# Attention of the sampled tokens and the merge of the branches as one stage

**Profile.** How to read it: one execution, slowest core, us unless ns; L and a number is a source line. 1 busy time by engine, 2 the same in 40 slices (tenths; PEclk the granted TensorE clock), 3 DMA queues, 4 the chain that set the end, 5 groups by cost and what they waited for, 6 DMA issues and landing times. The chain is left out here.

```text
span 2968.0 us, 45562 instructions
## 1 busy us (share of the span) xinstructions
PE 2817.2 (95%) x16342; PEld 2723.3 (92%) x16342; DVE 1688.1 (57%) x2688; ACT 1145.7 (39%) x2032; POOL 407.9 (14%) x570
## 2 busy tenths in 40 slices
PE   7999998999999968989969999999999979999997
PEld 7999997888888858989969999999999979999997
DVE  6111115666666646545567788778877754453443
ACT  6000003444444433234345455454555444343332
POOL 1555001111111102320000000000111110010101
PEclk9999998999999969999979999999999989999999
DMA  6777213333333255452435443544344436444342
GB/s 245 257 261 254 72 63 104 94 91 91 91 91 93 81 179 191 163 206 93 154 147 210 154 175 125 216 149 176 126 176 157 167 113 196 148 153 148 132 148 81
DMA packets 225842, 443.05 MB, mean 149 GB/s; under 512 B 23168, under 2 KB 179392, under 8 KB 211648
## 3 DMA queue, kind: packets, MB, share of 16 engines
q1 hardware_dynamic: 219408, 395.63, 39.0%
q0 software_dynamic: 6336, 46.14, 4.2%
HBM read 321.38 MB, written 121.48 MB: 149 GB/s over the span
## 5 line engine op out<-in xcount | busy, mean ns | idle before, releaser
L328 PE MATMUL bank<-x_hi_ffn,pair_hi_ffn 128*128 128x346 f32 (+1 forms) x1848 | 596.2, 323 | 9.6 <-DVE x_lo_ffn L315 5.1
L329 PE MATMUL bank<-x_hi_ffn,pair_lo_ffn 128*128 128x346 f32 (+1 forms) x1848 | 596.0, 322 | 0.0
L330 PE MATMUL bank<-x_lo_ffn,pair_hi_ffn 128*128 128x346 f32 (+1 forms) x1848 | 595.3, 322 | 0.0
L137 PE MATMUL bank<-h_hi_sb,w_hi_sb 128*128 128x416 f32 x1400 | 503.1, 359 | 17.3 <-DVE h_lo_sb L568 11.7
L139 PE MATMUL bank<-h_lo_sb,w_hi_sb 128*128 128x416 f32 x1400 | 493.3, 352 | 0.0
L138 PE MATMUL bank<-h_hi_sb,w_lo_sb 128*128 128x416 f32 x1400 | 492.2, 352 | 0.0
L257 ACT ACTIVATE pair_hi_ffn<-pair_raw 128x512 fp32r<-128x512 f32 x448 | 280.6, 627 | 272.7 <-PE bank L330 272.4
L328 PEld LDWEIGHTS bank<-x_hi_ffn,pair_hi_ffn 128*128 128x128 f32 x1848 | 350.8, 190 | 12.2 <-DVE x_lo_ffn L315 6.3
L261 DVE TENSOR_TENSOR pair_lo_ffn<-pair_raw,pair_hi_ffn 128x512 fp32r<-128x512 f32 x448 | 307.0, 689 | 81.0 <-ACT pair_hi_ffn L257 67.3
L329 PEld LDWEIGHTS bank<-x_hi_ffn,pair_lo_ffn 128*128 128x128 f32 x1848 | 349.6, 189 | 0.0
L330 PEld LDWEIGHTS bank<-x_lo_ffn,pair_hi_ffn 128*128 128x128 f32 x1848 | 349.4, 189 | 0.0
(11 more groups left out here) (284 smaller groups left out, 4242.5 us busy)
## 6 DMA issues: line engine op xcount, KB each, us to landing
pair_raw<-w_ffn_sums SPq DMA_DIRECT2D x64, 1024.0 KB, 6.7
pair_raw<-w_ffn_in SPq DMA_DIRECT2D x64, 768.0 KB, 4.5
z<-z_stage_sb SPq DMA_DIRECT2D x175, 208.0 KB, 1.9
w_raw_out<-w_ffn_out SPq DMA_DIRECT2D x60, 512.0 KB, 3.3
src_raw_out<-act SPq DMA_DIRECT2D x55, 416.0 KB, 4.3
x_pre<-w_ffn_in POOLq DMA_DIRECT2D x22, 1024.0 KB, 5.7
w_ffn_sums<-x_pre POOLq DMA_DIRECT2D x22, 1024.0 KB, 4.4
w_raw_sb<-w_in SPq DMA_DIRECT2D x35, 512.0 KB, 4.0
```

Source lines behind the costliest of these rows:

```text
L137: pe.matmul(out, w_hi, x_hi, start=first, stop=False)
L328: pe.matmul(out, w_hi, x_hi, start=k == 0 and q < 4, stop=False, skip_group_check=True)
L329: pe.matmul(out, w_lo, x_hi, start=False, stop=False, skip_group_check=True)
L330: last = pe.matmul(out, w_hi, x_lo, start=False, stop=k == 3, skip_group_check=True)
```

**Old kernel.**

| | us |
|---|---|
| median of 3 runs (2970.45 to 2974.2) | 2971.69 |
| the profiled execution | 2969.94 |
| its span in the profile | 2968.0 |
| TensorE matmul busy | 2817.2 (95%) |
| VectorE busy | 1688.1 (57%) |
| ScalarE busy | 1145.7 (39%) |
| GpSimd busy | 407.9 (14%) |
| mean granted TensorE clock | 0.973 of full |

**Reference program.**

```python
def token_mixers(h, S0, kbuf, vbuf, ...):
    z = h @ w_in                      # 1024 columns in, split into the parts below
    q_a, k_a, v_a, r_a, g_a, q_b, k_b, v_b, gate_a, gate_b = _split(z, IN_SPLITS)
    log_a = log_sigmoid(r_a @ w_gate_up + b_gate) / 16
    o_a, S_new = gla_recurrence(q_a, k_a, v_a, log_a, S0)        # 4 heads, 64 x 128 state
    o_a = rmsnorm(o_a, gla_norm) * silu(g_a)
    o_b = sink_attention(q_b, k_all, v_all, rel, valid, sinks)   # window 128, 8 heads of 64
    merged = sigmoid(gate_a) * (o_a @ w_branch_a) + sigmoid(gate_b) * (o_b @ w_branch_b)
    return merged @ w_out, S_new, k_new, v_new
```

**Change tried.**

`sample_phase` and `merge_phase` become `sample_merge_phase`. Its small products are cut into groups (logits and values, scores, within, outputs, four state updates, turned probabilities, sum of squares, window output), and TensorE issues merge steps 0 to 3 between them; ScalarE and VectorE get an order to match. The operations of each group are those of before, but the state updates use one PSUM bank four times instead of four banks at once, and the two bank pairs of the first eight merge steps alternate (four pairs after that). The gates have three buffers instead of two, and are multiplied in place. The DRAM to DRAM copies of the caches are issued at the end of the merge.

The small inputs of the sampled tokens (`SampleInputs`) are loaded during the last window of the prompt's attention. The weight tiles 0 and 1 of the prompt's attention are loaded at the last tile of the stage before it, and of its eight constants two are loaded ahead of z, the other six from ScalarE's queue. The split of the merge's weight tile 1 moves from the end of the prompt's attention into the merged stage. The diff below leaves out the allocation of tiles and the bodies of the groups.

```diff
@@ -503,6 +506,11 @@
                 def body(n, pair, slot):
+                    if isinstance(n, int) and n == N_MIX - 1:
+
+                        sp.wait_ge(ws.lo_ready.sem, ws.lo_ready.count(N_MIX))
+                        for first in range(2):
+                            ws.prefetch(sp, dram["w_in"][N_MIX + first], first)
...
         @block.sync
         def _(sp):
-            for tile, src in loads:
-                sp.dma_start(tile[:], src).then_inc(S["att_const_in"].sem, 16)
+            for tile, src in first_loads:
+                sp.dma_start(tile[:], src).then_inc(S["att_first_in"].sem, 16)
 
...
+                if not more:
+                    inputs.load(sp)
...
-            ws.load(sp, 0, 0, 0)
-            ws.load(sp, 1, 0, 1)
...
+            for tile, src in loads:
+                act.dma_start(tile[:], src).then_inc(S["att_const_in"].sem, 16)
...
-            ws.split_hi(act, NWIN + 1, NWIN // 2, 1)
...
-            ws.split_lo(dve, NWIN + 1, NWIN // 2, 1)
...
+                if isinstance(i, int) and i == 0:
+                    pe.wait_ge(S["zeroed"].sem, S["zeroed"].count(9))
...
-            pe.wait_ge(S["att_const_in"].sem, S["att_const_in"].count(16 * len(loads)))
-            pe.wait_ge(S["zeroed"].sem, S["zeroed"].count(9))
+            pe.wait_ge(S["att_first_in"].sem, S["att_first_in"].count(16 * len(first_loads)))
             each_pair_ahead(pe, NWIN, body)
...
+    STEPS = [(n, b) for b in range(NB) for n in range(2)] + [(n, b) for n in range(2, NT) for b in range(NB)]
+    EARLY = 6
+    GATES = 3
...
+        dram, tokens = self.pg.dram, slice(SEQ, T)
+        z = dram["z"]
+        return [(self.gla[:], z[0:13, :, tokens].rearrange("t p c -> p t c")), (self.swa[:], z[13:19, :, tokens].rearrange("t p c -> p t c")),
+                (self.keep[:], dram["sample_keep"]), (self.causal[:], dram["sample_causal"]), (self.own_rows[:], dram["sample_rows"]),
+                (self.minus_sink[:], dram["sample_sinks"])]
+
+    LOADS = 6
+
+    def load(self, sp):
+        for tile, src in self.loads():
+            sp.dma_start(tile, src).then_inc(self.pg["smp_in"].sem, 16)
+
+
...
+            sp.dma_start(k_cache[:], dram["k_cacheT"]).then_inc(S["k_cache_in"].sem, 16)
+            sp.dma_start(bias[:], dram["sample_bias"]).then_inc(S["k_cache_in"].sem, 16)
+            load_o(0)
             for tile, src in late_loads:
                 sp.dma_start(tile, src).then_inc(S["smp_late_in"].sem, 16)
-            load_branches(pg, sp, o_raw, 0)
             sp.dma_start(rstd[:], dram["rstd1"]).then_inc(S["rstd1_in"].sem, 16)
-            load_branches(pg, sp, o_raw, 1)
-
-            for dst, src in out:
-                sp.dma_start(dst, src).then_inc(S["smp_out"].sem, 16)
+            load_gates(0)
+            load_o(1)
+            load_gates(1)
+            load_gates(2)
+            out_copies = [(dram["swa_k_sample"][:, 0:WIN - SLEN], dram["k_cache"][:, SLEN:]),
...
                 sp.dma_start(dram[name][:, WIN - SLEN:], kv_tok[0:NS, i]).then_inc(S["smp_out"].sem, 16)
+                    sp.wait_ge(S["o_out_ready"].sem, S["o_out_ready"].count(1))
+                    sp.dma_start(o_all[0:4, :, SEQ:T].rearrange("t p c -> p t c"), o_out[:]).then_inc(S["smp_o_stored"].sem, 16)
+                    sp.wait_ge(S["o_win_ready"].sem, S["o_win_ready"].count(1))
+                    sp.dma_start(o_all[4:8, :, SEQ:T].rearrange("t p c -> p t c"), o_win[:].rearrange("p t s c -> p t (s c)")
+                                 ).then_inc(S["smp_o_stored"].sem, 16)
+                    sp.wait_ge(S["u_read"].sem, S["u_read"].count(4))
+                    for t in range(2):
+                        sp.dma_start(dram["gla_state_sample"][:, 2 * t:2 * t + 2].rearrange("s h d v -> (h d) s v"), state_out[:, t]
+                                     ).then_inc(S["smp_out"].sem, 16)
+                    sp.wait_ge(S["smp_o_stored"].sem, S["smp_o_stored"].count(32))
+                    load_o(4)
+                if i + GATES < len(STEPS):
+                    load_gates(i + GATES)
+                if b == 1 and n + 2 < NT:
+                    ws.load(sp, n + 2, n // 2 + 1, n % 2)
+            for dst, src in out_copies:
+                sp.dma_start(dst, src).then_inc(S["smp_out"].sem, 16)
+            for i in range(len(STEPS) - 2, len(STEPS)):
+                store(i)
+            for slot in range(2):
+                sp.wait_ge(stored[slot].sem, stored[slot].count(NT * NB // 2 * 16))
+            sp.wait_ge(S["smp_out"].sem, S["smp_out"].count(16 * (2 + 2 + len(out_copies))))
 
...
+        @block.scalar
+        def _(act):
+            copy = lambda out, in_: nc.scalar.activation(out, in_, ACT.Copy)
+            flat = sq[:].rearrange("p h c -> p (h c)")
+
+            def high(b):
+                act.wait_ge(o_in[b % 2].sem, o_in[b % 2].count(16 * (b // 2 + 1)))
+                if b == 3:
+                    act.wait_ge(S["u_read"].sem, S["u_read"].count(4))
+                    act.wait_ge(S["o_out_ready"].sem, S["o_out_ready"].count(1))
+                if b == 4:
+                    act.wait_ge(S["smp_out"].sem, S["smp_out"].count(16 * 4))
+                for i in range(PAIRS):
+                    k = slice(2 * i, 2 * i + 2)
...
+            decay_logits()
+            turned_values()
+            ws.split_hi(act, 1, 0, 1, used=0)
+            decay_exps()
+            high(0)
+            probabilities()
+            sigmoid(0)
+            high(1)
+            square()
+            sigmoid(1)
+            high(2)
+            root()
+            sigmoid(2)
+            window_out()
+            sigmoid(3)
+            for i, (n, b) in enumerate(STEPS):
+                if i > 3:
+                    sigmoid(i)
+                if n == 0 and 2 <= b < NB - 1:
+                    high(b + 1)
+                if b == NB - 1 and n + 2 < NT:
+                    ws.split_hi(act, n + 2, n // 2 + 1, n % 2, used=done_with(n))
...
+            decays()
+            ws.split_lo(dve, 1, 0, 1)
+            decayed()
+            maximum()
+            low(0)
+            scale(0)
+            masked()
+            normalise()
+            gated(0)
+            states(0)
+            low(1)
+            gated(1)
+            turned_probabilities()
+            states(1)
+            low(2)
+            gla_out()
+            gated(2)
+            states(2)
+            gated(3)
+            states(3)
+            for i, (n, b) in enumerate(STEPS):
+                if i > 3:
+                    gated(i)
+                if n == 0 and 2 <= b < NB - 1:
+                    low(b + 1)
+                if b == NB - 1 and n + 2 < NT:
+                    ws.split_lo(dve, n + 2, n // 2 + 1, n % 2)
...
-            for i, (n, b) in enumerate(STEPS):
+            mm = nc.tensor.matmul
+
+            def products(i):
+                n, b = STEPS[i]
                 if b == 0:
                     pe.wait_ge(ws.hi_ready.sem, ws.hi_ready.count(n + 1))
                     pe.wait_ge(ws.lo_ready.sem, ws.lo_ready.count(n + 1))
-                if i >= 4:
-                    pe.wait_ge(S["parts_ready"].sem, S["parts_ready"].count(i - 3))
+                if (e := used_before(i)) is not None:
+                    pe.wait_ge(S["parts_ready"].sem, S["parts_ready"].count(e + 1))
                 for branch in range(2):
                     for k in range(4):
                         kk = 4 * branch + k
                         if n == 0 and kk % 2 == 0:
                             pe.wait_ge(S["o_lo_ready"].sem, S["o_lo_ready"].count(PAIRS * b + kk // 2 + 1))
-                        last = pg.split_matmul(bank(i, branch), ws.hi[n % 2][:, kk], ws.lo[n % 2][:, kk],
-                                               o_hi[:, kk, tokens(b)], o_lo[:, kk, tokens(b)], k == 0, k == 3)
+                        last = pg.split_matmul(bank(i, branch), ws.hi[n % 2][:, kk], ws.lo[n % 2][:, kk], o_hi[b][:, kk], o_lo[b][:, kk],
+                                               k == 0, k == 3)
                 last.then_inc(S["psum_full"].sem, 1)
...
+            logits_and_values()
+            scores()
+            within()
+            products(0)
+            outputs()
+            updates(0)
+            products(1)
+            turn_probabilities()
+            updates(1)
+            sum_squares()
+            products(2)
+            window_out()
+            updates(2)
+            products(3)
+            updates(3)
+            for i in range(4, len(STEPS)):
+                products(i)
```

More of the change, by code:

```diff
@@ L409, in ahead, with mixer_phases @@
         return Turn(self.pairs, p, m + p - p * self.pairs.count)
-def mixer_phases(pg, ws):
+def mixer_phases(pg, ws, small):
     nc, dram = pg.nc, pg.dram
@@ L649, in mixer_phases, with sb_small @@
             stores_passed(N_MIX)
-        attention_phase(pg, ws, h_hi, h_lo, evacuate, store, stores_passed)
+        def sb_small(name, shape):
```

(179 more changed lines are left out.)

477 lines of the change are left out of this document (172 added, 305 removed).

**Forecast.** TensorE was taken as the bound: 4 + 11 + 180 + 16 + 10 = 221 us instead of 249.6 gains 28.6; copies cost 2, attention's entry saves 4. Net 30.6 off 2971.7 gives 2941 us, 8 in 10 between 2931 and 2955.

**Outcome.** Change in run time: +0.32%.

The changed kernel takes 2981.41 us (median of 10 runs, 2976.4 to 2985.23) against 2971.85 before (10 runs, 2970.13 to 2974.2): 9.6 us more, a ratio of 1.0032 with a 95% interval of 1.0023 to 1.0041. The forecast was 2941. The profiled execution took 2984.78 us, near the slow end of these runs; its span is 2983.0.

The account below looks back on a forecast made before the run.

Parts of the forecast that it names:

- The start of the stage: From attention's end to the first merge product: the wait for the sampled tokens' inputs shrinks from 14 us to about 4.
- 4 + 11 = 15 us: Before merge step 0: 4 us waiting for sampled inputs, about 11 for decay chain, scores and first split on VectorE.
- 180 us for the merge's 960 products at the steady rate: In the merge: TensorE does 960 products at 267 in 50 us, taking 180 us.
- 180 + 16 + 10 = 206 us: On TensorE: 180 us of merge products, about 16 of small products, 10 for half clock and holes in first steps.
- The cache copies at the end, about 2 us: At the merge's end: the cache copies stand ahead of the last stores and cost about 2 us.
- The entry to the prompt's attention, about 4 us saved: TensorE's 10.0 us wait for its first inputs there loses about 4, with two loads instead of eight ahead.
- The way to the other side that was named: In the joined stage: small products stall nearly every link, TensorE stays at low clock through ten steps; 2978 us, slower 0.03.
- the 3% given to it: Chance of 0.03 that the whole kernel gets slower; another 0.03 for within 0.2%, 0.94 for faster by over 0.2%.
- the range: Whole kernel's time, 8 times in 10 between 2931 and 2955 us.

Follow-up runs that it names:

- the three kernels without the loop: Changed kernel with each store ahead of the gate loads (2944.82 us), that plus cache copies at merge step 20 (2945.35), or three output buffers (2945.4).
- the other four kernels with the joined stage: Changed kernel with stores ahead of gate loads (2944.82 us), cache copies at merge step 20 (2978.75), both edits (2945.35), or three output buffers (2945.4).

**Why the prediction was wrong.**

**The main cause of the outcome.** The change is a gain of about 26 us (some 3 of them ahead of the joined stage, see below) that the order of one DMA queue turned into a loss of 10. In the changed merge GpSimd's sum of step i waits until the store of step i-2 has left its buffer. SyncE issues that store only behind the gate loads of step i+2, and these wait for the sum of step i-1, since the gates are now freed by the sum and no longer by VectorE's product. Sum, gate issue, store issue and landing form a loop of 1.30 + 0.02 + 0.85 + 2.94 = 5.1 us, up to 8.15 where a weight load stands in between, while TensorE's step takes 4.53. With each store issued ahead of the gate loads, and nothing else changed, the kernel took 2944.8 us instead of 2981.4; against the kernel before in the same comparisons that is -26.4 and +9.6 us, so the loop costs about 36 us, a later end of the stage (9.35 us instead of 3.69) included. With a third output buffer and the queue as it was, it took 2945.4. In the profiles the next stage's first product comes 39.8 us earlier with the store put first: TensorE reaches the ninth merge step 7.6 us earlier and does the other 32 in 11.2 us less, VectorE ends 1.1 us behind it instead of 16, and the end of the stage is 5.7 us shorter.

**The start of the stage, right in kind, its time met by luck.** The forecast had the sampled tokens' first wait fall from 14 us to about 4, and the first merge product come 4 + 11 = 15 us after the attention's end. The wait is 5.5 us, and the product came 17.6 us after the attention's end (17.0 to 18.4 in the three kernels without the loop). That it still came at 1069.0, just where 15 us after the old end would put it, is because the attention itself ended 2.4 us earlier, which the forecast had booked as a separate gain.

**180 us for the merge's 960 products at the steady rate, the step that failed.** The rate was read from the merge before, 267 products in 50 us, and carried over as if TensorE alone set it. The forecast allowed 180 + 16 + 10 = 206 us from the first merge product to the last, and nothing for the gate loads and stores, though it named gate loads among the losses of the merge before. In the changed kernel it was 227.7, and VectorE's last product with the gates ended 16 us after that. With the loop broken it was 209: the sum was right for a merge bound by TensorE, and the changed merge isn't. The code showed it. These are the waits ahead of the gate loads on SyncE, before and now:

```diff
-                if i >= 2:
-                    sp.wait_ge(S["parts_ready"].sem, S["parts_ready"].count(i - 1))
...
+                if i >= GATES:
+                    sp.wait_ge(S["merged_ready"].sem, S["merged_ready"].count(i - GATES + 1))
```

Gate loads that waited for VectorE's product (`parts_ready` of step i-2 for the loads of step i) wait for GpSimd's sum (`merged_ready`) now, and the store of step i-2 stands behind the loads of step i+2 instead of those of step i. Each is a link of the loop by the code; the runs broke the second one and the output buffer's, and no run gave the products buffers of their own again. No row of the kernel before could show a loop that the change makes; it has to be followed through the waits in the code.

**The cache copies at the end, about 2 us, mis-sized in both directions.** In the changed kernel the end of the stage is 9.35 us, and 4.29 with the copies issued at merge step 20, so they stretch it by 5 us. With the store put first they stand in the same place of the queue and cost nothing (3.69 us, as before the change): SyncE issues them 6.8 us before VectorE is done with the merge, and 0.8 us before it in the changed kernel. That they are worth 5 us of the total was not resolved, 2978.75 us with the copies moved against 2981.41, with intervals that overlap.

**The entry to the prompt's attention, about 4 us saved, right in direction, too large for the wait it named.** TensorE's wait for z went from 10.0 to 8.2 us (7.9 to 8.5 in the other four kernels with the joined stage). The attention's last products ended at 1051.45 instead of 1053.87, 2.4 us earlier (2.7 to 4.2 in the other four); where the rest of that comes from was not looked into.

**The way to the other side that was named did not happen.** It was that the small products between the merge steps hold TensorE at its low clock. They stand in the same places in all five kernels with the joined stage, and with the loop broken the changed kernel is 26 us faster than the one before. The clock was indeed low in a part of the first steps: its mean from the first merge product to the start of the ninth step is 0.85 of full, and 0.89 with the store put first; what that cost was not measured. That the 2978 us given for this case lie near the measured 2981 is chance. The slow outcome had another cause, and so the 3% given to it was far too little: the range held only the question how much of the gain would arrive, not whether the new stage has a slower pace of its own.

**What to carry to other kernels.**

When a buffer's release moves to a later engine, follow each queue that waits for it once around: list for one steady step who waits for what, across loop turns, with the landing time of each DMA in it, and compare the sum with the step of the bottleneck. Put the instruction that frees somebody's buffer ahead of the one that waits for a later event, or give the buffer that it frees (here the output buffer) one more copy; either was worth about 36 us here. The sign of such a loop is a stretch of the profile in which all engines became less busy and one of them waits in every step for the landing of its own earlier store (here GpSimd for "DMA merged").

**What the runs showed of the hardware.**

**GpSimd's sum takes 1.09 us or 1.74 by what VectorE does beside it.** The same 128x416 addition of two SBUF tiles took 1.09 us in the changed kernel where it began while VectorE had nothing to do, and a median of 1.74 in the kernel with the store put first, where it begins while VectorE multiplies the next gates by the norm's factors, an operation with two SBUF inputs of 1.02 us. Those two rows of the kernel with the store put first, and the same pair in the changed kernel:

```profile
1183.74 1.02 DVE L1485 TENSOR_TENSOR gates_mrg<-gates_mrg,rstd_mrg 128x832 f32<-128x832 f32 x1
1183.96 1.74 POOL L1370 TENSOR_TENSOR merged_mrg<-gates_mrg 128x416 f32<-128x416 f32 x1 [2.79 <-DVE gates_mrg L1493]
```

```profile
1181.76 1.03 DVE L1485 TENSOR_TENSOR gates_mrg<-gates_mrg,rstd_mrg 128x832 f32<-128x832 f32 x1 [3.37 <-DMA gates_mrg<-z]
1182.44 1.30 POOL L1370 TENSOR_TENSOR merged_mrg<-gates_mrg 128x416 f32<-128x416 f32 x1 [3.73 <-DMA merged<-merged_mrg]
```

When the sum began, 0.80 us of VectorE's operation were left in the first pair and 0.35 in the second, and the sum took 0.65 and 0.21 us more than its 1.09: it grows with what is left of VectorE's operation, nearly one for one. A blocked sum is recorded as longer and not as later, so no idle time shows it. The Trainium skill, page "SBUF — State Buffer", section "SBUF: two separate sides", says that a VectorE operation with two inputs in SBUF and a GpSimd operation that reads SBUF exclude each other for a whole instruction. The trace agrees, to within 0.15 us in both pairs. This doesn't explain the loss, since the slower sums belong to the faster kernels.

**A store's time to land depends on what was issued right ahead of it.** 208 KB landed in a median of 1.9 us in the merge before and with the store put first, in 2.9 us right behind two gate loads of the same size (in the changed kernel and in the one with a third output buffer), and in 5.55 us in the one case followed here that had a weight load of 512 KB between them as well.

**A wait on a DMA queue holds up what stands behind it.** The Trainium skill, page "DMA: Bandwidth & Descriptors", section "Anatomy of one DMA — SWDGE (gpsimd) path", says that DMA engines don't wait on semaphores and that the issuing sequencer does so ahead of dispatch. The trace agrees: in the loop the store's issue came 0.85 us after that of the gate loads for whose semaphore SyncE had waited, although the store's own data had been ready for a whole step.

**The times of the kernels with the loop were less even.** The changed kernel's ten runs spread over 8.8 us, the six of the kernel with the cache copies issued at merge step 20 over 6.5, those of the kernel before over 4.1, and the three kernels with the loop broken over 2.4 to 4.5. These three had four runs each, so that this is an observation and no more.
